# Outputs of the last mixing pairs in runs, and slots refilled by two half loads

## The edit

The order of the units changes: k 12 is followed by outputs 8 to 11 in a row, then come k 13 to 15, the last values, memory keys 0 with outputs 12 to 15 behind it, memory values 0, the four memory queries, and the other memory units. Scores and turns of attentions 12 to 15 move to the units that follow their keys, 13 to 15 with a buffer each for the turned probabilities (pT_at), and their four mixes stand together in memory keys 0. The key slot joins the ring behind the scores of attention 15, now in the first of the last value units; tables and the last values' slot behind memory keys 0. Where a slot's unit is used by k 14, k 15, the last values or the memory units but the first (HALF_OWNERS), the next unit is loaded into it in two halves: the first once two quarters have been used, the second once all are. Loads of the memory tokens move with this, the root of their norm moves to memory keys 3, and the warming matmuls at the start go from 16 to 9.

```diff
-WARM = 16
+WARM = 9
...
-    for i in range(4):
-        plan += [("k", 12 + i), ("out", 8 + i)]
-    plan += [("v", V_C1, i) for i in range(4)]
-    plan += [("mk", 0), ("out", 12), ("mv", 0), ("out", 13), ("mk", 1), ("out", 14), ("mv", 1), ("out", 15)]
-    plan += [("mk", 2)] + [("xq", i) for i in range(4)] + [("mk", 3), ("mv", 2), ("mv", 3)]
+    plan += [("k", 12)] + [("out", 8 + i) for i in range(4)]
+    plan += [("k", 13), ("k", 14), ("k", 15)] + [("v", V_C1, i) for i in range(4)]
+    plan += [("mk", 0)] + [("out", 12 + i) for i in range(4)]
+    plan += [("mv", 0)] + [("xq", i) for i in range(4)]
+    plan += [("mk", 1), ("mv", 1), ("mk", 2), ("mk", 3), ("mv", 2), ("mv", 3)]
...
-HOST.update({AT["k", n + 1]: n for n in range(FIRST_B, FIRST_C1)})
-HOST.update({AT["v", V_C1, 2]: 12, AT["v", V_C1, 3]: 13, AT["mk", 0]: 14, AT["mv", 0]: 15})
+HOST.update({AT["k", n + 1]: n for n in range(FIRST_B, ATTENTIONS - 1)})
+HOST[AT["v", V_C1, 0]] = ATTENTIONS - 1
...
+SCORES_AT = {(HOST_OF[n], 1 if n < FIRST_B else 0): n for n in range(ATTENTIONS)}
+TURN_AT = {(HOST_OF[n], 2 if FIRST_B <= n < ATTENTIONS - 1 else 3): n for n in range(ATTENTIONS)}
+MIX_AT = {(AT["q", 1, n], 3): (n,) for n in range(FIRST_B)}
+MIX_AT.update({(HOST_OF[n], 3): (n,) for n in range(FIRST_B, FIRST_C1)})
+MIX_AT.update({(AT["mk", 0], 1): (12, 13), (AT["mk", 0], 3): (14, 15)})
...
-MEM_AT = {AT["mv", 0]: 0, AT["mk", 1]: 1, AT["xq", 3]: 2, AT["mv", 2]: 3}
-MEM_SPLIT_AT = {AT["v", V_C1, 0]: 0, AT["v", V_C1, 1]: 1, AT["mk", 1]: 2, AT["mv", 1]: 3}
...
-SLOT_FREE[KEY_SLOT] = AT["mv", 0]
-SLOT_FREE[TABLES] = SLOT_FREE[VALUES_C1] = AT["mk", 1]
+SLOT_FREE[KEY_SLOT] = AT["v", V_C1, 0]
+SLOT_FREE[TABLES] = SLOT_FREE[VALUES_C1] = AT["mk", 0] + 1
+BY_READER = (KEY_SLOT, TABLES, VALUES_C1)
...
+HALF_OWNERS = [v for v in SPLITS if SPLIT_AT[v] >= LAST_WHOLE and v != AT["mk", 0]]
+
+
+def by_halves(u):
+
+    s, used, turn = RING[u]
+    if used - 1 not in HALF_OWNERS or (s, used) in [(q[0], AT["mv", i] + 1) for i, q in enumerate(MEM_RING[:2])]:
+        return False
+    return turn > 1 or s in A_HI + A_LO + HI_SLOTS and s != VALUES_C1
+
+
+HALVED = [u for u in range(UNITS) if by_halves(u)]
+HALF_GROUP = {u: [w for w in HALVED if RING[w][1] == RING[u][1]] for u in HALVED}
+
+
...
+            def load_half(u, t):
+                sp.dma_start(ring(u, raw=True)[:, t * 2 * WIDE:(t + 1) * 2 * WIDE], half_piece(stream[u], t))\
+                    .then_inc(w_landed[RING[u][0]], 16)
+
...
+                if u in HALVED and u == HALF_GROUP[u][0]:
+                    sp.wait_ge(part_used, parts_before(SPLIT_AT[used - 1], 1))
+                    for w in HALF_GROUP[u]:
+                        load_half(w, 0)
...
+                elif u in HALVED:
+                    load_half(u, 1)
...
-                if n:
+                if 0 < n < 13:
                     act.wait_ge(mixed, n)
-                nc.scalar.activation(pT[:, :w], ps[:, turn_bank(n), :w], ACT.Copy).then_inc(pT_done, 1)
+                nc.scalar.activation(pT_at[n][:, :w], ps[:, turn_bank(n), :w], ACT.Copy).then_inc(pT_done, 1)
...
+                if step == ("mk", 3):
+                    root(N_MEM, (rstd_row, ps[:, 1, :MEM_LEN]),
+                         (rstd_mem, ps[:, 1, MEM_LEN:MEM_LEN + MB]), features=D_MODEL)
+                    use_table_of(ACT.Exp)
+                if in_quarters and kind == "k":
+                    next_hi(follower, 1, 2)
+                elif in_quarters and v not in MEM_SPLIT_AT and step != ("mv", 2):
                     next_hi(follower, *((2, 3) if step == ("mk", 0) else (1, 2, 3)))
...
+                if step == ("mk", 0):
+                    outputs(12)
+                    outputs(13)
+                if step == ("mv", 0):
                     for b in range(2):
                         add_part(0, b, b)
-                if v in OUTPUTS_AT:
-                    outputs(OUTPUTS_AT[v])
-                follower = LO_BESIDE.get(v)
-                in_quarters = v in LO_BESIDE and by_quarters(follower)
+                if step == ("mk", 3):
+                    invert(N_MEM, rstd_row, rstd_mem)
+                follower = BESIDE.get(v)
+                in_quarters = v in BESIDE and by_quarters(follower)
                 if step == ("mk", 0):
                     next_lo(follower, 0, 1)
+                    outputs(14)
+                    outputs(15)
                 elif in_quarters:
                     next_lo(follower, 0)
-                elif v in LO_BESIDE:
+                elif v in BESIDE:
                     split_lo(follower)
-                if v in HOST and HOST[v] >= FIRST_C1:
-                    softmax(HOST[v])
...
-                if n > FIRST_C1 + 1:
-                    pe.wait_ge(out_copied, n - 1)
...
-                pe.wait_ge(pT_done, n + 1)
+                pe.wait_ge(pT_done, n + 1 if n < FIRST_C1 else ATTENTIONS)
...
+                    pe.wait_ge(pT_done, ATTENTIONS - 1)
```

More of the change, by code:

```diff
@@ L118 @@
 BESIDE = {v: w for v, w in zip(SPLITS, SPLITS[1:])}
-LO_BESIDE = {AT["xq", 0] if w == AT["mk", 3] else v: w for v, w in BESIDE.items()}
 HOST = {AT["v", V_C0, n]: n for n in range(4)}
-HOST.update({AT["k", n + 1]: n for n in range(FIRST_B, FIRST_C1)})
-HOST.update({AT["v", V_C1, 2]: 12, AT["v", V_C1, 3]: 13, AT["mk", 0]: 14, AT["mv", 0]: 15})
+HOST.update({AT["k", n + 1]: n for n in range(FIRST_B, ATTENTIONS - 1)})
+HOST[AT["v", V_C1, 0]] = ATTENTIONS - 1
 HOST_OF = {n: v for v, n in HOST.items()}
[L126 to L133, removed]
+SCORES_AT = {(HOST_OF[n], 1 if n < FIRST_B else 0): n for n in range(ATTENTIONS)}
[3 more added lines that the diff above has]
+MIX_AT.update({(AT["mk", 0], 1): (12, 13), (AT["mk", 0], 3): (14, 15)})
 FOLD_Q = {AT["q", c, 3] + 1: c for c in range(4)}
@@ L142 @@
 AB_DONE_AT = AT["out", 7]
-MEM_AT = {AT["mv", 0]: 0, AT["mk", 1]: 1, AT["xq", 3]: 2, AT["mv", 2]: 3}
-MEM_SPLIT_AT = {AT["v", V_C1, 0]: 0, AT["v", V_C1, 1]: 1, AT["mk", 1]: 2, AT["mv", 1]: 3}
-MEM_TAKEN = {AT["mv", 0]: AT["mv", 0] + 1, AT["mk", 1]: AT["mv", 1] + 1, AT["xq", 3]: AT["mv", 3] + 1,
+MEM_AT = {AT["out", 14]: 0, AT["out", 15]: 1, AT["mk", 2]: 2, AT["mv", 2]: 3}
+MEM_SPLIT_AT = {AT["v", V_C1, 1]: 0, AT["v", V_C1, 2]: 1, AT["mk", 1]: 2, AT["mv", 1]: 3}
+MEM_TAKEN = {AT["out", 14]: AT["mv", 0] + 1, AT["out", 15]: AT["mv", 1] + 1, AT["mk", 2]: AT["mv", 3] + 1,
              AT["xo", 3]: AT["mv", 3] + 1}
-N_KEY, N_BA, N_C, N_MEM, N_H1, N_H2 = range(1, 7)
+N_KEY, N_BA, N_C, N_H1, N_MEM, N_H2 = range(1, 7)
 SLOTS = 27
@@ L185, in take @@
     def take(end):
-        slot = min((s for s in range(SLOTS) if free[s] is not None and s not in ends), key=lambda s: free[s])
+        slot = min((s for s in range(SLOTS) if free[s] is not None and s not in ends), key=lambda s: (free[s], s in BY_READER))
         used, free[slot] = free[slot], end
@@ L201 @@
 RING, MEM_RING, ENDS = ring_slots()
+HALF_OWNERS = [v for v in SPLITS if SPLIT_AT[v] >= LAST_WHOLE and v != AT["mk", 0]]
[6 more added lines that the diff above has]
+HALF_GROUP = {u: [w for w in HALVED if RING[w][1] == RING[u][1]] for u in HALVED}
 def whole_turn(u):
-    return sum(RING[w][0] == RING[u][0] and w not in QUARTERED for w in range(u + 1))
+    return sum((2 if w in HALVED else 1) for w in range(u + 1) if RING[w][0] == RING[u][0] and w not in QUARTERED)
 def whole_splits(u):
@@ L282, in build @@
         squares = bias
-        key_parts = grid(slot(KEY_SLOT, raw=True), WIDE)
-        late_keys = {13: key_parts[:, 3:4, :384], 14: chunk[:, 1:2, :384], 15: key_parts[:, 0:3, 384:]}
+        pT_at = [pT] * 13 + [chunk[:, 1, :], bias[:, 0, :], bias[:, 1, :]]
         mem_sum = grid(slot(HEADS, 0, MEM_LEN, raw=True), P)
@@ L309, in piece, with half_piece @@
             return unit.rearrange("(t r) (s n) -> t (r s) n", t=4, n=WIDE)[t]
+        def half_piece(unit, t):
+            return unit.rearrange("(t r) (s n) -> t (r s) n", t=2, n=2 * WIDE)[t]
         def ring(u, raw=False):
@@ L380, in values @@
             return (values_b, values_c, values_c1)[n // 4 - 1][:, :, n % 4 * P:(n % 4 + 1) * P]
-        def like_late(ap, n):
-            return ap.rearrange("p (a n) -> p a n", a=late_keys[n].shape[1])
         def k_bank(n):
@@ L389, in score_bank @@
         def score_bank(n):
-            return 6 if n < FIRST_C1 else n % 2
+            return 6 if n < ATTENTIONS - 1 else 1
         def turn_bank(n):
-            return 7 if n < FIRST_C1 else n % 2
+            return 7 if n < ATTENTIONS - 1 else 1
         def o_at(n, head):
@@ L560, in keys_hi @@
                 act.wait_ge(k_raw_done, k_count(n))
[L561 to L566, removed]
+                nc.scalar.activation(k_hi[:, :w], k_raw[:, :w], ACT.Copy).then_inc(k_hi_done, 1)
             def exponents(n):
@@ L597, in _ @@
                 if step == ("mk", 0):
-                    copy_turned(13)
                     next_hi(follower, 0, 1)
@@ L608, in _ @@
                         queries(n + 1)
-                    if n + 1 in late_keys:
```

(78 more changed lines are left out.)

## The computation

```python
def reference(x, mem, ...):
    a = rmsnorm(h, norm_mix)                       # h = x, 512 x 2048
    h = h + hybrid_mixer(a, w_in, ...)             # 32 heads of 64 in three mixers; w_in, w_out
    mem_n = rmsnorm(mem, norm_mem)                 # 256 x 2048
    h = h + memory_cross_attn(rmsnorm(h, norm_xattn), mem_n, wq, wk, wv, wo)   # 4 heads of 128
    h = h + swiglu(rmsnorm(h, norm_ffn), w_gate, w_up, w_down)                 # D_FF = 5632
    return rmsnorm(h, norm_final)

def hybrid_mixer(a, w_in, sinks, gain_a, gain_b, gain_c, w_out):
    qa, ka, va, qb, kb, vb, qc, kc, vc = split(a @ w_in)
    oa, ob = sliding_window_sink_attn(qa, ka, va), moba_attn(qb, kb, vb)
    oc = dilated_mixture_attn(qc, kc, vc)
    return concat(rmsnorm(oa, gain_a), rmsnorm(ob, gain_b), rmsnorm(oc, gain_c)) @ w_out
```

## Where the time went without the edit

| | us |
|---|---|
| kernel, median of 3 runs (lowest, highest) | 758.03 (756.81, 758.83) |
| the profiled execution's own time | 760.14 |
| span of the slowest core in it (all: 752.8 to 758.3) | 758.3 |
| TensorE busy | 659.7 (87%) |
| VectorE busy | 217.0 (29%) |
| ScalarE busy | 176.3 (23%) |
| data moved by DMA | 227.31 MB, mean 300 GB/s |

### One profiled run, no edit

One profiled execution on the slowest core, in us unless ns is written; L12 is line 12 of the kernel. 1 busy time (PEld: TensorE's weight loads), 2 busy tenths in 40 slices (PEclk: granted clock), 3 DMA queues, 4 the chain that ended last, 5 costly groups with the idle time before them and its releaser, 6 DMA issues.

```text
span 758.3 us, 9725 instructions; the slowest of 8 cores (752.8 to 758.3 us)
## 1 busy us (share of the span) xinstructions
PE 659.7 (87%) x4184; PEld 448.2 (59%) x4184; DVE 217.0 (29%) x424; ACT 176.3 (23%) x314; POOL 9.2 (1%) x22
## 2 busy tenths in 40 slices
PE   9999999999999999999989999866666666657676
PEld 8888787778877878877846666423332323223332
DVE  5954433435444246568621000000000000000000
ACT  6842423223422235555421000000000000000011
POOL 0000000000000000000000000000000000000000
PEclk9999999999999999999999999999999999999999
DMA  9999985646999878999999999999999999999993
GB/s 260 325 321 337 331 239 167 188 128 194 314 303 296 257 233 239 336 317 339 341 330 341 341 339 340 330 339 339 340 338 332 342 338 340 330 332 340 341 330 125
DMA packets 36204, 227.31 MB, mean 300 GB/s; under 512 B 4417, under 2 KB 5185, under 8 KB 10177
## 3 DMA queue, kind: packets, MB, share of 16 engines
q1 hardware_dynamic: 34706, 223.24, 89.5%
q0 software_dynamic: 1024, 3.15, 1.4%
q10 hardware_dynamic: 432, 0.30, 0.1%
HBM read 226.15 MB, written 0.52 MB: 299 GB/s over the span
## 4 chain that ended last, share of the span: by engine, by line
PE 60%; DMA 36%; DVE 2%; ACT 1%; issue 0%; SPq 0%; POOL 0%; ACTq 0%; DVEq 0%; POOLq 0%
DMA raw<-stream 36%; PE ps L1196 12%; PE ps L1070 10%; PE ps L1072 9%; PE ps L1071 9%; PE ps L1219 7%; PE ps L1231 2%; PE ps L1234 2%; PE ps L1237 2%; PE ps L1324 1%; PE ps L1265 1%; PE ps L1121 1%; PE ps L1267 1%; PE ps L1268 1%; PE ps L1098 1%; PE ps L1203 1%
## 5 line engine op out<-in xcount | busy, mean ns | idle before, releaser
L1196 PE MATMUL ps<-raw,own 128*64 128x256 f32 x1728 | 207.3, 385 | 65.2 <-DMA raw<-stream 64.5
L1196 PEld LDWEIGHTS ps<-raw,own 128*64 128x64 f32 x1728 | 125.0, 137 | 142.8 <-DMA raw<-stream 77.3
L1070 PE MATMUL ps<-slot 128*128 128x512 f32 (+2 forms) x368 | 135.8, 369 | 0.2 <-DVE raw L864 0.2
L1072 PE MATMUL ps<-slot 128*128 128x512 f32 (+2 forms) x368 | 132.2, 359 | 0.0
L1071 PE MATMUL ps<-slot 128*128 128x512 f32 (+2 forms) x368 | 132.2, 359 | 0.0
L1219 PE MATMUL ps<-raw 128*64 128x512 f32 x336 | 88.6, 602 | 23.6 <-DMA raw<-stream 23.6
L897 DVE TENSOR_TENSOR raw<-ps,rstd_tok 128x512 f32<-128x512 f32 x11 | 7.6, 691 | 311.5 <-PE ps L1363 311.5
L1070 PEld LDWEIGHTS ps<-slot 128*128 128x128 f32 x368 | 69.2, 188 | 16.8 <-issue 9.5
L698 ACT ACTIVATE raw<-ps 128x512 f32<-128x512 f32 x11 | 6.6, 597 | 290.0 <-PE ps L1196 290.0
L1072 PEld LDWEIGHTS ps<-slot 128*128 128x128 f32 x368 | 69.2, 188 | 8.0
L1071 PEld LDWEIGHTS ps<-slot 128*128 128x128 f32 x368 | 69.3, 188 | 7.0
(11 more groups left out here) (160 smaller groups left out, 474.5 us busy)
## 6 DMA issues: line engine op xcount, KB each, us to landing
raw<-stream SPq DMA_DIRECT2D x200, 1024.0 KB, 28.1
raw<-stream SPq DMA_DIRECT2D x24, 256.0 KB, 13.3
raw<-x_keys SPq DMA_DIRECT2D x3, 1024.0 KB, 13.6
raw<-mem SPq DMA_DIRECT2D x4, 512.0 KB, 11.0
raw<-bias_table POOLq DMA_DIRECT2D x8, 192.0 KB, 7.5
raw<-x_keys SPq DMA_DIRECT2D x4, 256.0 KB, 6.8
raw<-bias_table POOLq DMA_DIRECT2D x4, 256.0 KB, 3.5
raw<-x_own SPq DMA_DIRECT2D x1, 512.0 KB, 13.2
```

The costliest lines, as they stand in the source:

```text
L1070: mm(out, l_hi, r_hi, start=start, stop=False)
L1072: return mm(out, l_lo, r_hi, start=False, stop=stop)
L1196: last = mm(ps[half_rows(half), bank, first:first + HALF], own[:, k, :], ring(v, raw=True)[:, cols], start=k == 0, stop=k == KT - 1)
```

## Measured

Run time stayed within half a per cent, down by 0.49%.

| | before | changed |
|---|---|---|
| device time, median (lowest, highest), us | 758.43 (756.81, 759.80) | 753.76 (753.55, 754.50) |
| ratio, 95% interval | | 0.9951 (0.9936 to 0.9967) |
| span of the slowest core in the profiled execution, us | 758.3 | 752.7 |
| data moved | 227.31 MB | 227.31 MB |

The account below looks back on a forecast made before the run. TensorE's release of slots was to bound the kernel until the DMA queue fills for good, then full DMA engines. 758.0 - 5.6 - 1.5 + 0.5 = 751.4 us; predicted 751.5 us, range 747.5 to 757.

Parts of the forecast that it names:

- TensorE's release of slots bounds the first part, DMA the rest: Whole kernel: TensorE works without a gap and loads await slots; later sixteen full DMA engines, 337 to 343 GB/s, set the end.
- Outputs 8 to 11 in a row gain nothing by themselves: Before the last values: these outputs release the same units by 278 us, so alone they gain nothing.
- The queue fills for good 6 us earlier, worth 5.6 us: Between 276 and 294 us: earlier key slot and half slots remove idle DMA time of 1.9 + 3.2 + 0.5 us.
- Seven warming matmuls fewer, 1.5 us: Kernel start: 2.9 us less warming, counted as 1.5 us because data may come late; shifts every release.
- 0.5 us of waiting in the three key units: At k 13, 14 and 15 back to back: scores wait one quarter behind the key split, costing 0.5 us.
- The rival, that closer chains hold TensorE up by 10 us: Key units through memory queries: slots come late after 280 us, queue runs empty again, 762 us; chance of slower 0.07.

Follow-up runs that it names:

- the second trace: The changed kernel once more without edits, beside the kernel before on another chip: 757.10 us against 760.60 us, ratio 0.9946 (0.9926 to 0.9967).
- The first two traces: Profiles of the first comparison, one of the kernel before (758.43 us median) and one of the changed kernel (753.76 us), ratio 0.9951.

## Afterwards

### Why the prediction was right in its direction, and where its sum was off

**The main cause.** The DMA engines are full from about 300 us on, and the change has more weight data landed before that. On one chip, with the same clock at the start and the same DMA rate in both kernels, the changed kernel had 1.60 MB more landed by 300 us (79.21 against 77.61, mean of eight cores) and 1.19 MB more by 400 and by 700 us, which is 3.5 us at 336 GB/s. It was 3.5 us faster by the medians (757.10 against 760.60 us), 2.6 us by the mean of the eight spans. The one part that has a price is the slot of the keys: put back to its late place, with whole loads and 16 warming matmuls in both, it cost 1.6 us (752.72 against 751.12 us), one unit of lead (75.73 against 76.86 MB at 294 us), and left the DMA engines at a share of 0.19 instead of 0.86 from 282 to 288 us. That the gain runs only through the landed bytes is not shown: this lead of 1.13 MB was down to 0.19 MB by 700 us, 0.6 us, less than the time that it came with.

**TensorE's release of slots bounds the first part, DMA the rest.** This step, that a load waits for a slot up to some 290 us and the DMA engines set the pace behind it, held: their share is 1.00 from 400 to 700 us. The Trainium skill, on the page "DMA: Bandwidth & Descriptors", section "Specifications", has about 358 GB/s as the HBM limit of one core. The traces stay under it with full engines, at 335 to 342 GB/s over stretches of 100 us.

**Outputs 8 to 11 in a row gain nothing by themselves.** Held up to 294 us: the hole went from 252 to 276 us (shares 0.88 and 0.77, now 1.01 and 0.86) to 276 to 282 us (0.82, now 0.42). With only the new order left of the change (late key slot, whole loads, 16 warming matmuls), 75.73 MB had landed by 294 us, less than the 76.17 MB of the old order with nine warming matmuls. But it made this up by 342 us (91.62 against 91.66 MB), and that kernel ran at 0.9978 of before (0.9967 to 0.9989), 1.3 us by the medians, 0.9 us by the mean spans. I said zero; the cause is open.

**The queue fills for good 6 us earlier, worth 5.6 us.** Mis-sized: of the lead of 1.60 MB at 300 us, 0.26 MB were there at 240 us, and the other 1.34 MB are 4.0 us at 336 GB/s. What failed with it is that I let a lead at 300 us go through to the end. Without the half loads 0.69 MB less had landed at 300 us, but as much at 380 us: in between, the kernel with half loads moved 330 GB/s with full engines and the one with whole loads 340 GB/s. The half loads then led again, by 0.97 MB at 400 us and 0.82 MB at 700 us, and the kernel without them was still as fast (751.12 against 752.21 us, both with 16 warming matmuls; mean spans 747.31 and 747.22 us). I priced half loads as earlier starts, and never asked what a load of half the size costs. Why the second lead bought nothing is open: from 700 to 730 us the kernel with half loads moved 340 GB/s and the one with whole loads 346, which is 0.5 of its 2.4 us.

**Seven warming matmuls fewer, 1.5 us.** Mis-sized. Three output units that both orders have behind k 11 began 0.6 us earlier on the mean of the eight cores (229.14 against 229.75 us). On core 4 the first products began 1.6 us earlier (5.70 against 7.29 us), but those of the second quarter only 1.15 us (8.97 against 10.12 us), as TensorE waited for its split to be done. In the kernel before alone, nine instead of 16 were worth 0.9 us by the medians (753.08 against 754.01 us) and 0.3 us by the mean spans, ratio 0.9988 (0.9978 to 0.9999).

**0.5 us of waiting in the three key units.** The sign was right and the cause wrong: TensorE does not wait there, it has more to do. Attention work that stood beside the last values now stands in the key units, 9.2 us each instead of 8.52, 2.0 us for the three. So on core 4 the last values began not 1 us earlier but 0.7 us later (278.52 against 277.82 us).

**The rival, that closer chains hold TensorE up by 10 us,** did not come: TensorE is busy 5.98 to 6.00 us of every 6 from 240 to 348 us in the changed kernel, on all cores of the second trace, and the share of the DMA engines is 0.99 to 1.00 from 288 to 348 us.

**The number.** 753.76 us lies in the range of 747.5 to 757, 2.3 us over the 751.5. The forecast was 6.5 us below its start of 758.0 us; the first medians differ by 4.7 us, and those of one chip by 3.5 us, about half of the forecast. The first two traces carried two differences that are not the change's: a DMA rate of 341 instead of 338 GB/s, for the changed kernel, worth over 3 us between 400 and 700 us, and a granted clock of 0.81 to 0.96 early on, against it, which left 62.02 MB landed by 240 us where its second trace had 62.89, an estimate of 2.6 us. That the two nearly cancel is luck.

### What to carry to other kernels

Where slots of a ring gate the loads, add up the landed bytes of both traces instead of comparing holes: a hole that moves is worth nothing by itself. Follow the sum to the end of the kernel and set it beside the time, as a lead early on need not arrive: of two leads here, one of 0.82 MB at 700 us came with no gain, and one that had shrunk to 0.19 MB came with 1.6 us. One slot returned just ahead of the deepest hole did more than 22 units loaded in halves. And before a transfer is cut in two for an earlier start, price the smaller transfer at full engines.

### What the runs showed of the hardware

- The same kernel took 758.43, 754.01 and 760.60 us in three sets of runs, and its full DMA queue moved 337 to 338 GB/s, 341 GB/s (traced with nine warming matmuls) and 335 GB/s. The last two sets are two chips. A difference of 0.5% between two kernels can't be read from traces of two chips.
- The kernel with half loads had 3,973 packets under 8 KB in a stretch of 80 us, the one with whole loads 644, and they moved 330 against 340 GB/s. The Trainium skill, page "DMA: Bandwidth & Descriptors", section "Specifications", puts the size from which a transfer runs at line rate at 512 bytes. The extra packets here are 4 KB (half of a row of 8 KB), and the stretch was still 3% slower; whether the packet or the number of loads does it was not measured apart.
- On cores 2 and 3 of the kernel before the granted clock was 0.81 from 400 to 500 us, while cores 0 and 1 of the same die had 1.00 and 0.98 with the same work; the spans were 758.8 us and 755.7 to 756.6 us. The Trainium skill's page "TensorE: Matmul & The Clock Gate", in its Part 1, has a current limiter that takes a whole die to 13/16 of the clock. The level agrees, the whole die does not.
- The low clock early in the first trace of the changed kernel (0.81 to 0.96, from 10 to 50 us on all cores, to 60 us on cores 0 to 3) did not come back in two further traces with nine warming matmuls, one of them of the same kernel (1.00 from 10 to 60 us on all cores). What set it off is open.
